# Three small edits in a transformer kernel of many stages: an f32 mask product, a regrouped pair of scan products, and a bias that moves into an exponential

### Which function is being tuned?

```python
# forgetting_attention, one block of 128 queries, 8 heads of 64
logits = (jnp.einsum('bhqd,bhkd->bhqk', qb, k).astype(jnp.float32) * scale
          + cb[..., None] - c[:, :, None, :])
logits = jnp.where(key_pos[None, :] <= q_pos[:, None], logits, -jnp.inf)
p = jax.nn.softmax(logits, axis=-1)
return jnp.einsum('bhqk,bhkd->bhqd', p.astype(v.dtype), v)

# _chunk_gated_delta, 8 heads of 128, run forward and backward in time
gc = jnp.cumsum(chunks(g[..., None])[..., 0], axis=-1)
decay = jnp.where(tri, jnp.exp(jnp.where(tri, gc[..., :, None] - gc[..., None, :], 0.0)), 0.0)
a_mat = jnp.where(strict, jnp.einsum('bhnid,bhnjd->bhnij', kb, k) * decay, 0.0)
t_mat = lax.linalg.triangular_solve(eye + a_mat, jnp.broadcast_to(eye, a_mat.shape),
                                    left_side=True, lower=True, unit_diagonal=True)
u = jnp.einsum('bhnij,bhnjd->bhnid', t_mat, vb)
```

### Which lines change?

It has three parts. In the attention stage the unit matrix and the mask are no longer copied to bf16; the product reads the f32 originals. In the scan the far products of the two directions are issued one direction after the other, each with its own wait, in place of alternating between the directions head by head. Also in the scan, the negative row sums are no longer added by GpSimd; ScalarE adds them as the bias of the exponential, which is issued once for each of the four heads.

```diff
@@ fox_stage
-    short_unit, short_bar = [m.at(FOX_SHORT_AT + i * P // 2, P // 2).bitcast(BF16) for i in range(2)]
...
-            if i == 0:
-                pe.wait_ge(m.sem("shortened"), m.count("shortened", 2))
-            pe.matmul(out[:, b * P:width], short_unit, short_bar, start=False, stop=True).then_inc(m.up("scored"), 1)
+            pe.matmul(out[:, b * P:width], m.ident[:, :], m.bar[:, 1, :], start=False, stop=True).then_inc(m.up("scored"), 1)
...
-        act.activation(short_unit, m.ident[:, :], ACT.Copy).then_inc(m.up("shortened"), 1)
-        act.activation(short_bar, m.bar[:, 1, :], ACT.Copy).then_inc(m.up("shortened"), 1)
@@ gdn_scan_stage, TensorE
-        def far_left(t):
-            for d in range(2):
-                pe.wait_ge(sem("xcopy", d), count("xcopy", d, 6 * t + 6))
+        def far_left(t, d):
+            b, near, far = B[d], half[d], half[1 - d]
+            pe.wait_ge(sem("xcopy", d), count("xcopy", d, 6 * t + 6))
             for h in range(GH):
-                for d in range(2):
-                    near, far = half[d], half[1 - d]
-                    last = pe.matmul(compact(d, YB)[far, h, :], B[d]["EA"][t % 2][near, h, far], B[d]["XC"][near, h, :],
-                                     start=True, stop=True)
-                    if h == GH - 1:
-                        last.then_inc(up("yfar", d), 1)
-
-        def far_right(t):
-            for d in range(2):
-                pe.wait_ge(sem("yneg", d), count("yneg", d, t + 1))
-                pe.wait_ge(sem("zdiag", d), count("zdiag", d, t + 1))
+                last = pe.matmul(compact(d, YB)[far, h, :], b["EA"][t % 2][near, h, far], b["XC"][near, h, :],
+                                 start=True, stop=True)
+            last.then_inc(up("yfar", d), 1)
+
+        def far_right(t, d):
+            b, near, far = B[d], half[d], half[1 - d]
+            pe.wait_ge(sem("yneg", d), count("yneg", d, t + 1))
+            pe.wait_ge(sem("zdiag", d), count("zdiag", d, t + 1))
             for h in range(GH):
-                for d in range(2):
-                    near, far = half[d], half[1 - d]
-                    last = pe.matmul(compact(d, YB)[near, h, :], B[d]["YC"][far, h, :], B[d]["ZF"][far, h, far],
-                                     start=True, stop=True)
-                    if h == GH - 1:
-                        last.then_inc(up("zfar", d), 1)
+                last = pe.matmul(compact(d, YB)[near, h, :], b["YC"][far, h, :], b["ZF"][far, h, far],
+                                 start=True, stop=True)
+            last.then_inc(up("zfar", d), 1)
...
-            far_left(t)
+            far_left(t, 0)
+            far_left(t, 1)
...
-            far_right(t)
+            far_right(t, 0)
+            far_right(t, 1)
@@ gdn_scan_stage, ScalarE
-            act.activation(e, e, ACT.Exp).then_inc(up("eexp", d), 1)
+            for h in range(GH):
+                last = act.activation(e[:, h, :], e[:, h, :], ACT.Exp, bias=gcol(NEG_GC, tiles[d][t], d, h))
+            last.then_inc(up("eexp", d), 1)
@@ gdn_scan_stage, GpSimd
-            pool.tensor_tensor(e, e, wide(m.bar[:, d, :]), ALU.add).then_inc(m.gchain.up(), 1)
-            pool.wait_ge(m.gchain.sem, m.gchain.now())
-            pool.tensor_tensor(e, e, gcols(NEG_GC, tiles[d][t], d), ALU.add).then_inc(up("barred", d), 1)
+            pool.tensor_tensor(e, e, wide(m.bar[:, d, :]), ALU.add).then_inc(up("barred", d), 1)
```

More of the change, by code:

```diff
@@ L1471, in fox_rows @@
                              ALU.mult, ALU.add).then_inc(m.up(made), 1)
-FOX_SHORT_AT = 5120
 def fox_stage(m, v):
```

### What did one profiled run look like?

One profiled execution on the slowest core, in us unless ns is written; L12 is line 12 of the kernel. 1 busy time (PEld: TensorE's weight loads), 2 busy tenths in 40 slices (PEclk: granted clock), 3 DMA queues, 4 the chain that ended last, 5 costly groups with the idle time before them and its releaser, 6 DMA issues. The chain is left out here.

```text
span 2636.3 us, 45928 instructions
## 1 busy us (share of the span) xinstructions
PE 2535.9 (96%) x18800; PEld 2114.5 (80%) x18800; DVE 1642.7 (62%) x2479; ACT 790.0 (30%) x1363; POOL 1202.0 (46%) x958
## 2 busy tenths in 40 slices
PE   8999999999899999999898989999899999999998
PEld 6878888888578888878787878885798888788887
DVE  7869848651568939758665566544787336771551
ACT  3224214231334404333544255422463100220000
POOL 3545555555335555533542264222443555454553
PEclk9999999999999999999999999999999999999999
DMA  4233333332024343322011111111111222222222
GB/s 166 83 125 140 126 127 144 103 115 96 1 80 160 129 143 135 114 72 73 34 40 54 48 42 28 42 44 44 51 25 65 96 96 96 80 96 96 96 98 78
DMA packets 51176, 229.47 MB, mean 87 GB/s; under 512 B 5281, under 2 KB 12465, under 8 KB 32433
## 3 DMA queue, kind: packets, MB, share of 16 engines
q1 hardware_dynamic: 50992, 226.84, 24.8%
HBM read 224.65 MB, written 2.17 MB: 86 GB/s over the span
## 5 line engine op out<-in xcount | busy, mean ns | idle before, releaser
L246 POOL TENSOR_TENSOR ring_rounded<-ring,ring_rounded 128x512 fp32r<-128x512 f32 (+2 forms) x711 | 950.6, 1368 | 1043.4 <-DVE ring_rounded L237 754.4
L300 PE MATMUL psum<-arena_rounded,ring_rounded 128*128 128x512 f32 (+1 forms) x2820 | 1093.5, 388 | 32.2 <-DVE arena_rounded L651 10.0
L301 PE MATMUL psum<-arena_rounded,ring_rounded 128*128 128x512 f32 (+1 forms) x2820 | 1084.2, 384 | 0.0
L302 PE MATMUL psum<-arena_rounded,ring_rounded 128*128 128x512 f32 (+1 forms) x2820 | 1083.8, 384 | 0.0
L300 PEld LDWEIGHTS psum<-arena_rounded,ring_rounded 128*128 128x128 f32 x2820 | 532.0, 189 | 148.2 <-issue 25.7
L302 PEld LDWEIGHTS psum<-arena_rounded,ring_rounded 128*128 128x128 f32 x2820 | 531.7, 189 | 106.6
L301 PEld LDWEIGHTS psum<-arena_rounded,ring_rounded 128*128 128x128 f32 x2820 | 532.2, 189 | 103.0 <-issue 1.0
L237 DVE CAST ring_rounded<-ring 128x2048 fp32r<-128x2048 f32 (+5 forms) x134 | 145.5, 1086 | 474.8 <-PE psum L302 457.7
L849 ACT ACTIVATE arena<-psum,vectors 128x512 f32<-128x512 f32 x88 | 67.9, 772 | 256.6 <-DVE psum L889 256.6
L262 ACT ACTIVATE ring_rounded<-ring 128x2048 fp32r<-128x2048 f32 (+1 forms) x57 | 104.6, 1835 | 102.0 <-PE psum L302 67.0
L2216 DVE SCALAR_TENSOR_TENSOR arena<-psum,vectors,arena 128x510 f32<-128x510 f32 (+3 forms) x160 | 95.9, 638 | 12.3 <-ACT arena L2142 9.7
(11 more groups left out here) (459 smaller groups left out, 3266.4 us busy)
## 6 DMA issues: line engine op xcount, KB each, us to landing
ring<-in_w_up SPq DMA_DIRECT2D x44, 1024.0 KB, 4.8
arena<-in_w_mod SPq DMA_DIRECT2D x48, 512.0 KB, 5.5
ring<-in_w_down SPq DMA_DIRECT2D x32, 704.0 KB, 4.0
ring<-in_w_mup SPq DMA_DIRECT2D x16, 1024.0 KB, 4.9
ring<-in_w_mdown SPq DMA_DIRECT2D x16, 1024.0 KB, 4.9
ring<-in_w_gdn SPq DMA_DIRECT2D x12, 1024.0 KB, 4.8
ring<-in_w_lru_in SPq DMA_DIRECT2D x10, 1024.0 KB, 4.8
ring<-in_w_odd_in SPq DMA_DIRECT2D x10, 1024.0 KB, 4.8
```

What stands on the lines that cost most here:

```text
L246: last = pool.tensor_tensor(self.rounded(low), raw, self.rounded(high).bitcast(F32), ALU.subtract)
L300: pe.matmul(out, r(wh), r(xh), start=start, stop=False)
L301: pe.matmul(out, r(wh), r(xl), start=False, stop=False)
L302: return pe.matmul(out, r(wl), r(xh), start=False, stop=stop)
```

### How fast was the old version?

| what | value |
|---|---|
| median of 3 runs | 2638.63 us (2636.69 to 2643.33) |
| the profiled execution: time, span | 2638.63 us, 2636.3 us |
| its mean granted TensorE clock | 0.993 |
| TensorE busy | 2535.9 us, 96% of the span |
| VectorE, ScalarE, GpSimd busy | 1642.7, 790.0, 1202.0 us |
| attention stage, 669 to 740 us: TensorE busy, granted clock | 63.22 us of 71, 0.98 |
| first scan, 1270 to 1400 us: TensorE busy, granted clock | 116.95 us of 130, 1.00 |
| GpSimd's addition of the negative sums (L2701), both scans | 20 times 1.04 us |
| ScalarE waiting for it ahead of the exponential (L2661) | 9.9 us, in 6 of 20 cases |

### What happened to the run time?

Change in run time: +0.58%.

| | time, median | ratio to before, 95% interval |
|---|---|---|
| before, beside the change | 2638.63 us | |
| with the change | 2653.76 us (2652.43 to 2660.25, 5 runs) | 1.0058 [1.0041, 1.0076] |
| with the change, timed a second time | 2654.23 us (2652.72 to 2655.11, 5 runs), before 2639.36 | 1.0053 [1.0038, 1.0068] |

The change makes the kernel slower by 14 to 15 us. Slower was forecast as the likeliest outcome, but the range ended at 2652.5 us and the size was wrong: 8.9 us expected, 15 measured.

A forecast was written before the change was run, and what follows sets the result against it. The prediction took TensorE as nearly full, busy 63.2 of 71 us in the attention stage and 117.0 of 130 in the first scan. 4.7 + 6.6 - 2 = +9.3 us, lowered to +8.9, gave 2647.5 us, range 2641 to 2652.5.

The forecast's parts named there:

- The mask product in its stage: Attention stage: f32 mask matmul takes 0.22 in place of 0.06 us, +5.1 us over 32 steps, counted as 4.7.
- That nothing else hangs on the mask product: Mask matmul: the forecast counted its cost in the attention stage only, 4.7 us, with no term for the scans.
- The far products: Scans, two places in each of 12 turns: separate directions show 0.25 or 0.85 us a turn, +6.6 us.
- a reason for a faster kernel: Scan far products: grouping starts the first direction's chain sooner; part of the faster case, about 2628 us, chance 0.02 beyond 0.3%.
- The exponentials: Scan, ScalarE: four instructions of about 0.25 us, 1.0 for 0.62 us, fit into the gap before the next copy.
- the forecast -2: Scan: GpSimd loses 1.04 us ahead of the exponential; at most 2.4 us come back, counted as 2.

### Why the size was wrong

**The main cause.** The change costs 14 to 15 us (1.0058 and 1.0053 in two timings). About 5 us are the mask product in its own stage; about 4.5 us are the two scan edits (with both and without the mask product the kernel took 1.0017 of the time before); the remaining 4 to 5 us come from the mask product too, but they are paid in the scans, more than 500 us later, because its 64 additional TensorE instructions move all later code. The size of this last part is an estimate: it is the difference of three timings, each known to 2 to 5 us, and they allow anything from nothing to 10 us. That it exists was shown by adding 64 idle instructions to the kernel before, without the product: three turns of the scans (a turn is one tile's work in both directions; these are the fourth of the first scan and the third and fourth of the second), untouched by that edit, went from 70.5 to 74.3 us, against 75.7 with the product itself. And with the whole change, 192 further instructions, so that the scans' code stood 256 instructions behind its place in the kernel with the scan edits alone, brought those turns from 75.0 back to 69.7 us and both scans from 329.3 to 319.9 us. These turns all ran at the full clock; in both scans whole the clock has a share, as the trace with 329.3 us held two falls of it more. In the other trace of the whole change those three turns took 73.0 us, with one fall in them. Over all ten traces they took 69.2 to 70.5 us in the six with the code in its old place or 256 instructions on, and 73.0 to 75.7 us in the four with it 52 to 64 instructions on; how long the gaps are differs from one execution to the next.

**The mask product in its stage: right.** Forecast was 0.16 us a step in 32 steps, of which 4.7 us would show, since TensorE has almost no slack there. The stage grew from 73.91 to 78.81 us, by 4.90; the product takes 0.22 in place of 0.06 us to the next group.

**That nothing else hangs on the mask product: wrong, and not thought of.** The forecast priced an instruction by its time where it stands. The profile of the kernel before already shows that code has to arrive: its queue of instructions holds 138 packets with 2.26 MB, so 16 KB each, and TensorE's code, 35505 instructions in the compiled program, is 2.27 MB; with 192 instructions more there are 139 packets. In the scans, where some 1280 TensorE instructions are run in 24 us, a packet comes every 4 to 5 us at the median, and TensorE's unnamed gaps (idle time that no engine and no data transfer ended) appear or vanish with the place of the code in these packets. Each of the 21 such gaps of more than 0.4 us, in the first five turns of both scans of ten traces, ended 2.3 to 2.8 us after a packet had started. The Trainium skill, "Advanced Engine Details and Errata", section "ISA Cache", states cache lines of 16 KB with 256 instructions; the packets of this trace agree, and the shift by 256 that brought the old turns back fits it. That a gap is the wait for such a packet follows from these times; no row names it. A gap can cost more than itself: of six gaps of 1.2 to 1.5 us, five were followed within 1.5 us by a stretch at a granted clock of 0.50.

**The far products: wrong.** The forecast was +6.6 us, on the ground that records of one quadrant of the array follow each other every 0.058 us, so that two directions one after the other would take 0.46 us more at each of 24 places. Timed alone the regrouping came to 1.0004 [0.9993, 1.0014] of the time before, about 1 us and 3.7 at most. Two steps failed. The sixteen records took 0.91 in place of 0.68 us, so 0.23 more, not 0.46: in the trace the records of the second direction start while three of the first are still to come, and then go side by side with them. And as each direction now has its own wait, the first goes on sooner: ScalarE idled 0.22 instead of 0.67 us before the far copies, and TensorE 0.67 instead of 0.93 us before the next level. In the second to fourth turns the edit even saved 0.1 us each (142.4 for 143.2 us in six turns); in the fifth, where TensorE is fuller (98% busy in the kernel before, 89 to 94% in the others), it cost 0.2 us. The forecast had this second effect as a reason for a faster kernel but gave it almost nothing. The Trainium skill, "TensorEngine Tiling (Array Packing)", section "Key Properties", states that different tiles can execute in parallel; the overlap of the two directions agrees.

**The exponentials: wrong in price, and by the traces in sign.** The forecast was 0.25 us each, 1.0 for 0.62 us, hidden in the gap before the next copy, and 2 us back from GpSimd. They last 0.388 us and start every 0.29 us, so that eight take 2.44 us and a direction 1.22. The Trainium skill, "ScalarE: Activation LUTs", section "What ACT_TABLE_LOAD costs", gives 280 ns and 0.833 ns an element for an ACTIVATE whose bias is a pointer, and 93 ns of overlap with the next; for 128 elements that is an estimate of 387 ns and of a start every 294 ns, and the trace's 388 and 290 agree. The forecast had taken its 0.25 us from a copy without such a bias (0.28 us in its row). The gap was real in the second and fifth turns, 1.0 to 1.2 us wide, but the first turn of a scan has none: there ScalarE loads its table for 1.28 us first, and in the kernel before the next copy starts at 1291.94 us, right behind exponentials that end at 1291.92. The 1.29 us more go straight to TensorE, which has no other work at that place of the turn. In five traces with exponentials by heads, eight of ten first turns had the clock at half speed right behind this gap, and none of ten in five traces with the old exponential there. The first turns took 24.1 us on average against 21.8. That is 2.4 us a scan, 4.8 us in all, by profiles; by the timings of this edit alone it was 1.8 us [-1.3, +5.0], which holds both that and less, and excludes the forecast -2. What GpSimd gave back is small: with this edit alone the second to fourth turns of both scans took 142.9 for 143.2 us, since the copy that came at least 0.3 us sooner in the third and fourth was followed by one that waits for TensorE, and the two fifth ones 51.6 for 52.4. With the first turn left in the old way the kernel took 0.9994 [0.9984, 1.0004] of the time before, so that the forecast -2 is not excluded for the other turns.

**The sum.** For the two scan edits together the forecast was 6.6 - 2 = 4.6 us and about 4.5 were measured, but that is luck, by two errors that cancel: the far products cost some 5 us less, and the exponentials cost where they were to give. With the mask product's 4.9 us in its stage that makes the forecast 9 us. By this account what put the time beyond the range is the step that was left out, the 4 to 5 us by the place of the code.

**What stays open.** How much of the 4 to 5 us beyond its stage the mask product costs when it is alone. It took 1.0020 of the time before, 2.6 to 7.9 us; its medians say 6.8 us, so about 2 beyond the stage. The kernel with 64 idle instructions was 8.9 us slower, 6.9 of them in and ahead of the attention stage, which leaves 2 us as well. With the whole change and 192 more instructions the median rose by 5.3 us though the first score came 11.6 us later, so some 6 us came back. So the place of the code seems to cost about 2 us without the scan edits and 4 to 6 with them, by single traces; why, was not settled.

### What carries over to other kernels?

Read the slack of the turn that has least beside it, the first or the last, and not only that of the steady ones; a small instruction's price is taken from one with the same kind of operands. Where an engine runs many short instructions, its code has to arrive as well: gaps that nothing releases and that move when an edit elsewhere adds or drops instructions are of this kind, and a control that adds as many idle instructions shows it. Before a regrouping of independent products is priced, ask which waits it splits, since the sooner start of the first half can pay for the loss of overlap.

### What was unexpected of the hardware?

- TensorE's records are not started strictly in the order of the program. In the profile of the whole change, records of the next group (L2441) lie between those of the far products (L2497), and so they do in the kernel before:

```profile
1337.54 0.27 PE L2441 MATMUL psum<-ident,arena 64*64 64x64 f32 x1
1337.59 0.22 PE L2497 MATMUL psum<-arena 64*64 64x64 f32 x1
1337.64 0.22 PE L2441 MATMUL psum<-ident,arena 64*64 64x64 f32 x1
1337.65 0.22 PE L2497 MATMUL psum<-arena 64*64 64x64 f32 x1
```

- A wait that is already met is not free on TensorE: 64 instructions of two waits each started every 0.11 us, 7.1 us together, and made its first score 5.6 us later in a stretch where it had 4.0 us to spare.
- Where the clock falls is a property of the run as much as of the program. The first turn of a scan took 20.8, 22.2 or 22.8 us without the small exponentials, with no, one early or one late fall of the clock in it, and 23.8 where the late one lasted 6.8 us.
